# A two-layer hybrid model on one core: the fifth weight group's load on ScalarE's queue, x's norm pair by pair, and the step sizes' logarithm with two silus at an earlier place

## The chip, the cores and the metric

The kernel runs on 1 core of one Trainium2 chip. The metric is the device time of one execution, in microseconds. The engines named here are TensorE (PE, matmuls), VectorE (DVE), ScalarE (ACT), GpSimd (POOL) and SyncE (SP, which issues DMAs).

## What is computed

Two blocks of two layers each on a sequence of 256 tokens of width 1024, all in float32. The change lies in the start of the first block's first layer:

```python
h = rmsnorm(x, attn_norm_g[layer])
proj = h @ w_in[layer]
gm_u, gm_v, ssm_z, ssm_xbc, ssm_dt, da_q, da_k, da_v, gates = split_cols(proj, IN_SIZES)
# mamba2_mixer:
xbc = jax.nn.silu(causal_dwconv(xbc, conv_w, conv_b))          # 1536 channels, 4 taps
xs, bm, cm = split_cols(xbc, (SSM_INNER, SSM_GROUPS * SSM_STATE, SSM_GROUPS * SSM_STATE))
dt = jax.nn.softplus(dt_raw.astype(jnp.float32) + dt_bias.astype(jnp.float32))
y = ssd_scan(xs.reshape(bsz, s, SSM_HEADS, SSM_HEAD_DIM), dt, a_log, ...)
```

After it come the gated scan, a spatial gating, a differential attention, three gated branches, an output projection and a feed-forward net, then the second layer, and then a second block of another build with two layers of its own.

## The kernel before, in words

Weights come in groups of at most 1 MB, numbered through the whole program by q. Each goes through five slots in SBUF: SP loads group q into slot q % 5 of `w_raw` once TensorE is through with group q - 5 (`load`, lines 480 to 492); ScalarE rounds it to fp32r (`high_part`, `w_hi`, three slots); VectorE, and GpSimd for the back halves of the fourth to sixth groups, subtract that from the whole to get the low part (`low_part`, `w_low`). TensorE makes each product from three: high by high, high by low, low by high. All copies of one engine run in the order in which they are written; semaphores order the engines among each other.

The first six groups are the 1536 columns of `ssm_xbc` (`XBC0` to `XBC5`). The first two hold 512 columns by 512 rows each, the others 256 columns by 1024 rows. The first two work on x times the gains, and their results are scaled with the norm afterwards; from the third on TensorE works on the normed x, which VectorE makes in four pairs of 128-row tiles (`normed`, lines 1657 to 1662, two STTs to a pair), ScalarE rounds (`norm_high`, line 1227) and VectorE takes the low part of (`split_low`, line 1747). The third group's high products wait for the pairs one after the other (`high_first`, line 829 on, high products in lines 852 and 853, low ones in line 848).

The first three groups are loaded at the start in two halves each (`first_load`), the fifth and sixth also in two halves (`IN_HALVES`, lines 487 to 490). ScalarE copies the halves of the first three with `front_high` (line 1287) and `back_high` (line 1293). Row steps of 256 columns are packets of 1 KB.

Behind the groups' products come their takers: ScalarE opens a convolution (line 1273), VectorE adds the other three taps (line 1765), ScalarE applies silu in place (`xbc_silu`, line 1337). The step sizes dt go through `dt_sum`, `dt_abs`, `dt_exp` (ScalarE), `dt_one` (VectorE), `dt_ln` (ScalarE) and `dt_finish` (VectorE). Behind the eighth group TensorE opens the scan (`scan_open`, line 944 on): it waits for all six silus, transposes, and then wants the step sizes from `dt_finish` (its last line is 1858). For each group both engines first take its result, then run what the table `early` holds for it, then the weights' copy of the group three further on (`split_behind`), then what the table `after` holds. So behind `XBC5` it is the ninth group's weights that are copied (line 439).

Of the kernel before, what the change touches and what calls it, by code (L numbers as in the profile page):

```python
# [42 lines left out]
def build_program(nc, t_in, out):  # L43
# [100 lines left out]
    with ctx:  # L144
# [333 lines left out]
        def _(sp):  # L478
            def load(b, i, n, source):
                q = at_group(b, i, n)  # L480
                sp.wait_ge(group_done, q + 1)
                sp.sem_inc(loads_cleared, 1)
                place = group_view(raw, q % LOW, GROUPS[q][3])
                if isinstance(source, list):
                    for h, part in enumerate(source):
                        sp.dma_start(place[:, :, 256 * h:256 * h + 256], part).then_inc(w_loaded[q % LOW], 16)
                elif q in IN_HALVES:
                    cut = FRONT[KD]
                    sp.dma_start(place[:, 0:cut, :], source[:, 0:cut, :]).then_inc(step("w_front_in4" if q == 4 else "w_front_in0"), 16)  # L489
                    sp.dma_start(place[:, cut:, :], source[:, cut:, :]).then_inc(w_loaded[q % LOW], 16)  # L490
                else:
                    sp.dma_start(place, source).then_inc(w_loaded[q % LOW], 16)
# [669 lines left out]
        def _(act):  # L1162
# [132 lines left out]
            def first_high(q):  # L1295

                front_high(q)
                back_high(q)

            x_squares(1, 0, 0, 0)  # L1300
            act.wait_ge(step("first_gains_in"), 16)
            xg_high(1, 0, 0, 0)
            xg_high(1, 0, 0, 1)
            first_high(0)
            x_squares(1, 0, 0, 1)
            for i in range(LAYERS):
# [4 lines left out]
                if i == 0:  # L1311
                    norm_root(1, i, 0)
                    first_high(1)
                    front_high(at_group(1, 0, 2))
                    norm_high(1, i, 0, A_H, range(0, 2))
                    back_high(at_group(1, 0, 2))
                    norm_high(1, i, 0, A_H, range(2, PAIRS))
                    act.wait_ge(step("cols_in"), 16)
# [78 lines left out]
                def yc_high():  # L1397
                    act.wait_ge(step("o_turned"), i + 1)
                    A(ahi[:, A_YC:A_YC + 4, :], pA.rearrange("p a (j t) -> p (a j) t", t=S), ACT.Copy).then_inc(step("yc_hi"), 1)

                early = dict(GA2=qk_copy, BB1=yc_high)
                after = dict(
                    XBC1=lambda: xbc_silu(0), XBC2=lambda: xbc_silu(1), XBC3=lambda: xbc_silu(2),
                    XBC4=dt_exp, XBC5=lambda: (dt_ln(), xbc_silu(3), xbc_silu(4), xbc_silu(5)),
                    QK2=lambda: (lam_exp(), rows_exp(0, 0)), V0=lambda: rows_exp(0, 1),
# [219 lines left out]
        def _(dve):  # L1625
# [74 lines left out]
            def norm(b, i, which, a0, late):  # L1700
# [6 lines left out]
                if (b, i, which) == (1, 0, 0):  # L1707
                    first_low(1, lambda: norm_rstd(1))
                    for c in range(2):
                        for p in (2 * c, 2 * c + 1):  # L1710
                            normed(b, which, p)
                        for p in (2 * c, 2 * c + 1):
                            split_low("h_hi", p + 1, slice(a0 + 2 * p, a0 + 2 * p + 2), h32[:, 2 * p:2 * p + 2, :], "h_ready")
                    low_part(V, at_group(b, i, at_name[b][late]))
# [106 lines left out]
            for i in range(LAYERS):  # L1821
# [229 lines left out]
                def yc_low():  # L2051
                    split_low("yc_hi", i + 1, slice(A_YC, A_YC + 4), pA.rearrange("p a (j t) -> p (a j) t", t=S), "yc_ready")

                early = dict(
                    XBC2=dt_sum, XBC5=dt_finish, QK0=lambda: (run_split(), chunk_open(0)), QK2=lambda: seg(0, 0), V0=lambda: (y_take(0, 0), seg(0, 1)),
                    Z0=lambda: y_take(0, 1), Z1=lambda: chunk_open(1), Z2=lambda: seg(1, 0),
# [3 lines left out]
                after = dict(  # L2060
                    XBC3=dt_abs, XBC4=dt_one, QK1=lam_sums,
                    QK2=lambda: (dec_mul(0, 0), lam_value()), V0=lambda: dec_mul(0, 1), Z2=lambda: dec_mul(1, 0),
# [415 lines left out]
```

## Time and profile before

| | us |
|---|---|
| median of 3 runs | 1808.0 (1807.98 to 1808.39) |
| the profiled execution | 1808.69 |
| its span in the profile | 1806.6 |
| TensorE busy | 1795.3 (99% of the span) |
| VectorE busy | 1389.9 (77%) |
| ScalarE busy | 1043.7 (58%) |

A busy TensorE is not TensorE at its peak: ends of matmuls are modelled. What it loses is read from waits, and from the distance between the starts of its instructions. The granted clock was 0.999 of full speed.

### The profile page before, as it was taken

To read this page: it belongs to the slowest core of one execution; us is meant where nothing else is said; L and a number is where in the kernel's file an instruction comes from. 1 tells how busy PE (TensorE), PEld (TensorE's weight loads), DVE (VectorE), ACT (ScalarE), POOL (GpSimd) and SP (SyncE) were. 2 spreads that over 40 slices of the span, in tenths; PEclk is the share of its full clock that TensorE was granted. 3 is DMA by queue.
4 is the path that set the end of the run, shared out by engine and by line. 5 is a ranking of instruction groups with operands and counts; after the bars stand their busy time and mean duration, and the time that the engine had idled before them with its cause. 6 is when DMAs were issued, how large, how long until landed. Compare 5 with 4: busy or idle time off the path is not lost.

```text
span 1806.6 us, 25876 instructions
## 1 busy us (share of the span) xinstructions
PE 1795.3 (99%) x10122; PEld 1563.6 (87%) x10122; DVE 1389.9 (77%) x2056; ACT 1043.7 (58%) x1293; POOL 18.4 (1%) x45
## 2 busy tenths in 40 slices
PE   9999999999999999999999999999999999999998
PEld 8888889888988888998888888898889888889887
DVE  7978887997697888799867756679957765578974
ACT  6657646775564874577645456555544456556543
POOL 1000000000000000000000000000000000000000
PEclk9999999999999999999999999999999999999999
DMA  9976556655988665555555565555556565555553
GB/s 222 212 163 157 175 181 194 202 190 186 182 157 171 159 175 184 166 188 189 197 183 191 174 195 183 182 167 193 191 178 200 179 192 188 174 182 183 193 180 105
DMA packets 255056, 327.99 MB, mean 182 GB/s; under 512 B 26004, under 2 KB 169632, under 8 KB 254936
## 3 DMA queue, kind: packets, MB, share of 16 engines
q1 hardware_dynamic: 254672, 326.00, 61.3%
q8 instruction: 80, 1.31, 0.3%
q14 instruction: 40, 0.33, 0.1%
q10 hardware_dynamic: 264, 0.35, 0.1%
HBM read 325.23 MB, written 1.09 MB: 181 GB/s over the span
## 4 chain that ended last, share of the span: by engine, by line
PE 95%; SPq 2%; DMA 1%; DVE 1%; ACT 0%; issue 0%; DVEq 0%; ACTq 0%
PE psum L736 21%; PE psum L675 16%; PE psum L677 15%; PE psum L676 15%; PE psum L747 11%; PE psum L663 6%; PE psum L783 5%; DMA w_raw<-in_w_in 1%; PE psum L895 1%; SPq L489 1%; PE psum L977 0%; PE psum L1138 0%; PE psum L1118 0%; PE psum L1125 0%; PE psum L686 0%; PE psum L1116 0%
## 5 line engine op out<-in xcount | busy, mean ns | idle before, releaser
L439 ACT ACTIVATE w_hi<-w_raw 128x2048 fp32r<-128x2048 f32 (+2 forms) x307 | 570.3, 1858 | 282.7 <-PE psum L677 244.6
L416 DVE TENSOR_TENSOR w_low<-w_raw,w_hi 128x1024 fp32r<-128x1024 f32 (+1 forms) x310 | 374.7, 1209 | 228.8 <-ACT w_hi L439 221.5
L675 PE MATMUL psum<-w_hi,act 128*128 128x512 f32 x1248 | 492.5, 395 | 0.0
L677 PE MATMUL psum<-w_hi,act 128*128 128x512 f32 x1248 | 486.4, 390 | 0.0
L676 PE MATMUL psum<-w_low,act 128*128 128x512 f32 x1248 | 486.0, 389 | 0.0
L736 PE MATMUL psum<-act,w_hi 128*128 128x512 f32 x1664 | 391.5, 390 | 0.0
L736 PEld LDWEIGHTS psum<-act,w_hi 128*128 128x128 f32 x1664 | 308.0, 188 | 62.0 <-DVE xbc L2345 0.5
L420 DVE TENSOR_TENSOR w_low<-w_raw,w_hi 128x1024 fp32r<-128x1024 f32 (+2 forms) x307 | 360.6, 1174 | 0.0
L677 PEld LDWEIGHTS psum<-w_hi,act 128*128 128x128 f32 x1248 | 234.2, 188 | 49.3
L675 PEld LDWEIGHTS psum<-w_hi,act 128*128 128x128 f32 x1248 | 234.5, 188 | 47.8 <-ACT gates L1256 0.8
L676 PEld LDWEIGHTS psum<-w_low,act 128*128 128x128 f32 x1248 | 234.6, 188 | 46.5
L747 PEld LDWEIGHTS psum<-act,w_low 128*128 128x128 f32 x1664 | 208.7, 191 | 5.5
L747 PE MATMUL psum<-act,w_low 128*128 128x256 f32 x1664 | 210.6, 283 | 0.0
L663 PE MATMUL psum<-act,w_hi 128*128 128x256 f32 x576 | 105.7, 285 | 0.3 <-DVE act L1747 0.2
L783 PE MATMUL psum<-act,w_hi 128*128 128x256 f32 x576 | 104.8, 284 | 0.0
L1765 DVE SCALAR_TENSOR_TENSOR tmp<-tmp,cols 128x255 f32<-128x255 f32 x216 | 94.9, 481 | 11.9 <-issue 6.5
L663 PEld LDWEIGHTS psum<-act,w_hi 128*128 128x128 f32 x576 | 89.7, 191 | 1.7 <-DVE act L1747 0.9
L783 PEld LDWEIGHTS psum<-act,w_hi 128*128 128x128 f32 x576 | 90.2, 192 | 0.5
L1227 ACT ACTIVATE act<-tmp 128x512 fp32r<-128x512 f32 x76 | 47.6, 627 | 73.5 <-DVE tmp L2156 33.3
L1469 ACT ACTIVATE tmp<-tmp 128x512 f32<-128x512 f32 x44 | 27.9, 633 | 93.7 <-DVEq L2139 69.8
L783 PE MATMUL psum<-act,w_low 128*128 128x256 f32 x288 | 81.5, 283 | 0.0
L663 PE MATMUL psum<-act,w_low 128*128 128x256 f32 x288 | 81.4, 283 | 0.0
(288 smaller groups left out, 1584.4 us busy)
## 6 DMA issues: line engine op xcount, KB each, us to landing
w_raw<-in_w_in SPq DMA_DIRECT2D x119, 1024.0 KB, 6.0
w_raw<-in_w_up SPq DMA_DIRECT2D x40, 1024.0 KB, 5.1
w_raw<-in_ffn_w_up SPq DMA_DIRECT2D x36, 1024.0 KB, 5.0
w_raw<-in_ffn_w_down SPq DMA_DIRECT2D x16, 1024.0 KB, 5.6
w_raw<-in_w_down SPq DMA_DIRECT2D x16, 1024.0 KB, 5.0
w_raw<-in_w_branch_b SPq DMA_DIRECT2D x8, 1024.0 KB, 5.0
w_raw<-in_w_out SPq DMA_DIRECT2D x8, 1024.0 KB, 5.0
w_raw<-in_ffn_w_up SPq DMA_DIRECT2D x16, 512.0 KB, 4.7
```

The source lines that it names most:

```text
L416: dve.tensor_tensor(lo[:, 0:cut, :], of[:, 0:cut, :], hi[:, 0:cut, :], ALU.subtract).then_inc(w_lo_front, 1)
L420: dve.tensor_tensor(lo[:, cut:, :], of[:, cut:, :], hi[:, cut:, :], ALU.subtract).then_inc(w_lo_back, 1)
L439: act.activation(group_view(whi, q % HIGH, g), group_view(raw, q % LOW, g), ACT.Copy).then_inc(w_hi, 1)
L663: last = mm(o, held, moved, start=start and k == ks[0] and m == 0, stop=stop and k == ks[-1] and m == 2, skip_group_check=shared)
L675: mm(o, xh, hi[:, k, :], start=g["opens"] and k == 0, stop=False)
L676: mm(o, xh, lo[:, k, :], start=False, stop=False)
L677: last = mm(o, xl, hi[:, k, :], start=False, stop=g["closes"] > 0 and k == g["kt"] - 1)
L736: last = mm(o, hi[:, k, f], both[:, g["tile"] + k, :, :], start=k == 0 and not low_first, stop=k == g["kt"] - 1 and low_first, skip_group_ ...
L747: last = mm(o[:, 1, :], lo[:, k, f], ahi[:, g["tile"] + k, :], start=k == 0 and low_first, stop=k == g["kt"] - 1 and not low_first, skip_g ...
L783: last = mm(o, held, moved, start=(half, t, k, m) == (0, 0, 0, 0), stop=half == 1 and k == 3 and m == 2, skip_group_check=True)
L1227: A(ahi[:, tiles, :], src, ACT.Copy).then_inc(step(done), 1)
L1765: last = STT(dst[t][:, o], src[:, s], col(b, wkey, tiles[t] * taps + tap), dst[t][:, o], ALU.mult, ALU.add)
```

## The change

It has three parts, all in the first layer of the first block.

1. The fifth group (`XBC4`, q = 4, 1 MB) is no longer loaded by SP in `load` but by ScalarE (`fifth_load`), in the same two halves: the first behind the copy of the first group, the second between the front and back copies of the second group. SP still waits and counts for it in `load`, and goes on to the step weights (`dtw`) and the sixth group.
2. x's norm: VectorE makes pair 0 and pair 1, then takes the low part of pair 0, makes pair 2, takes the low part of pair 1, and so on, where it made two pairs and took two low parts. ScalarE rounds pair 0 ahead of the third group's front copy, and pairs 1 and 2 ahead of its back copy.
3. The steps' logarithm and the silus of the fourth and fifth groups run on ScalarE ahead of the ninth group's weights instead of behind them, and `dt_one` on VectorE ahead of the eighth group's low parts.

```diff
--- before.py
+++ after.py
@@ -484,6 +484,8 @@
                 if isinstance(source, list):
                     for h, part in enumerate(source):
                         sp.dma_start(place[:, :, 256 * h:256 * h + 256], part).then_inc(w_loaded[q % LOW], 16)
+                elif q == IN_HALVES[0]:
+                    pass
                 elif q in IN_HALVES:
                     cut = FRONT[KD]
                     sp.dma_start(place[:, 0:cut, :], source[:, 0:cut, :]).then_inc(step("w_front_in4" if q == 4 else "w_front_in0"), 16)
@@ -1297,11 +1299,21 @@
                 front_high(q)
                 back_high(q)
 
+            def fifth_load(part):
+
+                q, cut = IN_HALVES[0], FRONT[KD]
+                of, at = weight_source(1, 0, G1[q]), group_view(raw, q, G1[q])
+                if part:
+                    act.dma_start(at[:, cut:, :], of[:, cut:, :]).then_inc(w_loaded[q], 16)
+                else:
+                    act.dma_start(at[:, 0:cut, :], of[:, 0:cut, :]).then_inc(step("w_front_in4"), 16)
+
             x_squares(1, 0, 0, 0)
             act.wait_ge(step("first_gains_in"), 16)
             xg_high(1, 0, 0, 0)
             xg_high(1, 0, 0, 1)
             first_high(0)
+            fifth_load(0)
             x_squares(1, 0, 0, 1)
             for i in range(LAYERS):
                 if i:
@@ -1310,11 +1322,14 @@
                 xg_high(1, i, 0, 3)
                 if i == 0:
                     norm_root(1, i, 0)
-                    first_high(1)
+                    front_high(1)
+                    fifth_load(1)
+                    back_high(1)
+                    norm_high(1, i, 0, A_H, range(0, 1))
                     front_high(at_group(1, 0, 2))
-                    norm_high(1, i, 0, A_H, range(0, 2))
+                    norm_high(1, i, 0, A_H, range(1, 3))
                     back_high(at_group(1, 0, 2))
-                    norm_high(1, i, 0, A_H, range(2, PAIRS))
+                    norm_high(1, i, 0, A_H, range(3, PAIRS))
                     act.wait_ge(step("cols_in"), 16)
                 else:
                     split_late(1, i, "XBC2")
@@ -1399,9 +1414,11 @@
                     A(ahi[:, A_YC:A_YC + 4, :], pA.rearrange("p a (j t) -> p (a j) t", t=S), ACT.Copy).then_inc(step("yc_hi"), 1)
 
                 early = dict(GA2=qk_copy, BB1=yc_high)
+                if i == 0:
+                    early["XBC5"] = lambda: (dt_ln(), xbc_silu(3), xbc_silu(4))
                 after = dict(
                     XBC1=lambda: xbc_silu(0), XBC2=lambda: xbc_silu(1), XBC3=lambda: xbc_silu(2),
-                    XBC4=dt_exp, XBC5=lambda: (dt_ln(), xbc_silu(3), xbc_silu(4), xbc_silu(5)),
+                    XBC4=dt_exp, XBC5=lambda: (dt_ln(), xbc_silu(3), xbc_silu(4), xbc_silu(5)) if i else xbc_silu(5),
                     QK2=lambda: (lam_exp(), rows_exp(0, 0)), V0=lambda: rows_exp(0, 1),
                     Z2=lambda: rows_exp(1, 0), GV0=lambda: rows_exp(1, 1), GV1=gm_square, GU0=qk_square,
                     GU1=lambda: small_root(i, "qk_sums", qs, 64, "small_root"),
@@ -1706,11 +1723,11 @@
                 rstd_of("root", layer(b, i) * 2 + (which + 1), rstd, "rstd_ready")
                 if (b, i, which) == (1, 0, 0):
                     first_low(1, lambda: norm_rstd(1))
-                    for c in range(2):
-                        for p in (2 * c, 2 * c + 1):
-                            normed(b, which, p)
-                        for p in (2 * c, 2 * c + 1):
-                            split_low("h_hi", p + 1, slice(a0 + 2 * p, a0 + 2 * p + 2), h32[:, 2 * p:2 * p + 2, :], "h_ready")
+                    normed(b, which, 0)
+                    for p in range(PAIRS):
+                        if p + 1 < PAIRS:
+                            normed(b, which, p + 1)
+                        split_low("h_hi", p + 1, slice(a0 + 2 * p, a0 + 2 * p + 2), h32[:, 2 * p:2 * p + 2, :], "h_ready")
                     low_part(V, at_group(b, i, at_name[b][late]))
                     return
                 else:
@@ -2052,13 +2069,13 @@
                     split_low("yc_hi", i + 1, slice(A_YC, A_YC + 4), pA.rearrange("p a (j t) -> p (a j) t", t=S), "yc_ready")
 
                 early = dict(
-                    XBC2=dt_sum, XBC5=dt_finish, QK0=lambda: (run_split(), chunk_open(0)), QK2=lambda: seg(0, 0), V0=lambda: (y_take(0, 0), seg(0, 1)),
+                    XBC2=dt_sum, XBC4=lambda: None if i else dt_one(), XBC5=dt_finish, QK0=lambda: (run_split(), chunk_open(0)), QK2=lambda: seg(0, 0), V0=lambda: (y_take(0, 0), seg(0, 1)),
                     Z0=lambda: y_take(0, 1), Z1=lambda: chunk_open(1), Z2=lambda: seg(1, 0),
                     GV0=lambda: (y_take(1, 0), seg(1, 1)), GU0=lambda: (y_take(1, 1), gm_norm()), GU1=gm_out,
                     GA0=qk_norm, GA1=qk_rope, GA3=lambda: attn_max(0), GB1=lambda: wT_copy(0), GB2=lambda: o_take(0),
                     GB3=lambda: attn_max(1), GC0=lambda: attn_weights(1), GC3=lambda: wT_copy(1), BA0=lambda: o_take(1), BB2=yc_low)
                 after = dict(
-                    XBC3=dt_abs, XBC4=dt_one, QK1=lam_sums,
+                    XBC3=dt_abs, XBC4=lambda: dt_one() if i else None, QK1=lam_sums,
                     QK2=lambda: (dec_mul(0, 0), lam_value()), V0=lambda: dec_mul(0, 1), Z2=lambda: dec_mul(1, 0),
                     GV0=lambda: dec_mul(1, 1), GU0=qk_sums,
                     GA1=yz, GB1=yb_sums, GB3=yb_low,
```

ScalarE around the first copies, before (rows of `w_hi<-w_raw` copy weights, `act<-tmp` rounds the normed x):

```order
L1293 ACTIVATE w_hi<-w_raw 128x1024 [waits w_loaded0]
L1178 ACTIVATE tmp,small<-x 128x512 [waits x_added,x_right_in]
...
L1287 ACTIVATE w_hi<-w_raw 128x1024 [waits w_front_in1]
L1293 ACTIVATE w_hi<-w_raw 128x1024 [waits w_loaded1]
L1287 ACTIVATE w_hi<-w_raw 128x1024 [waits w_front_in2]
L1227 ACTIVATE act<-tmp 128x2x256 [waits h32_ready] x2
L1293 ACTIVATE w_hi<-w_raw 128x1024 [waits w_loaded2]
L1227 ACTIVATE act<-tmp 128x2x256 [waits h32_ready] x2
```

And now:

```order
L1295 ACTIVATE w_hi<-w_raw 128x1024 [waits w_loaded0]
L1309 DMA w_raw<-in_w_in 128x4x256
L1180 ACTIVATE tmp,small<-x 128x512 [waits x_added,x_right_in]
...
L1289 ACTIVATE w_hi<-w_raw 128x1024 [waits w_front_in1]
L1307 DMA w_raw<-in_w_in 128x4x256
L1295 ACTIVATE w_hi<-w_raw 128x1024 [waits w_loaded1]
L1229 ACTIVATE act<-tmp 128x2x256 [waits h32_ready]
L1289 ACTIVATE w_hi<-w_raw 128x1024 [waits w_front_in2]
L1229 ACTIVATE act<-tmp 128x2x256 [waits h32_ready] x2
L1295 ACTIVATE w_hi<-w_raw 128x1024 [waits w_loaded2]
L1229 ACTIVATE act<-tmp 128x2x256 [waits h32_ready]
```

Two issues came in, and the roundings of the normed x moved up between the weight copies. VectorE at the norm, before (`tmp<-psum,cols,rstd_all` norms, `act<-tmp,act` takes the low part):

```order
L1678 TENSOR_TENSOR w_low<-w_raw,w_hi 128x1024 [waits w_hi]
L1661 SCALAR_TENSOR_TENSOR tmp<-psum,cols,rstd_all 128x256 x4
L1747 TENSOR_TENSOR act<-tmp,act 128x2x256 [waits h_hi] x2
L1661 SCALAR_TENSOR_TENSOR tmp<-psum,cols,rstd_all 128x256 x4
L1747 TENSOR_TENSOR act<-tmp,act 128x2x256 [waits h_hi] x2
```

And now:

```order
L1695 TENSOR_TENSOR w_low<-w_raw,w_hi 128x1024 [waits w_hi]
L1678 SCALAR_TENSOR_TENSOR tmp<-psum,cols,rstd_all 128x256 x4
L1764 TENSOR_TENSOR act<-tmp,act 128x2x256 [waits h_hi]
L1678 SCALAR_TENSOR_TENSOR tmp<-psum,cols,rstd_all 128x256 x2
L1764 TENSOR_TENSOR act<-tmp,act 128x2x256 [waits h_hi]
L1678 SCALAR_TENSOR_TENSOR tmp<-psum,cols,rstd_all 128x256 x2
L1764 TENSOR_TENSOR act<-tmp,act 128x2x256 [waits h_hi] x2
```

The third pair's STTs now stand between the first two low parts. ScalarE from the eighth group's weights to the tenth's, before (line 1332 is the logarithm, 1337 silu, 439 a weights' copy):

```order
L1273 ACTIVATE xbc<-psum,cols 128x256
L439 ACTIVATE w_hi<-w_raw 128x2048 [waits group_done,w_loaded3]
L1332 ACT_TABLE_LOAD
L1332 ACTIVATE small<-small 128x32 [waits dt_inputs]
L1337 ACT_TABLE_LOAD
L1337 ACTIVATE xbc<-xbc 128x512 [waits xbc_conv] x3
L439 ACTIVATE w_hi<-w_raw 128x2048 [waits group_done,w_loaded4]
```

And now:

```order
L1275 ACTIVATE xbc<-psum,cols 128x256
L1347 ACT_TABLE_LOAD
L1347 ACTIVATE small<-small 128x32 [waits dt_inputs]
L1352 ACT_TABLE_LOAD
L1352 ACTIVATE xbc<-xbc 128x512 [waits xbc_conv] x2
L439 ACTIVATE w_hi<-w_raw 128x2048 [waits group_done,w_loaded3]
L1352 ACTIVATE xbc<-xbc 128x512 [waits xbc_conv]
L439 ACTIVATE w_hi<-w_raw 128x2048 [waits group_done,w_loaded4]
```

The ninth group's weights are now behind two table loads, the logarithm and two silus. TensorE's order is the same in both kernels.

## Rows read from the trace of the kernel before

**Rows 1.** Windows: stretch, length, busy PE, PEld, DVE, ACT, POOL; clock, DMA share, GB/s:

```profile
66.00:1790.00 1724.00, 1723.68 (x9660) 1500.17 (x9660) 1331.69 (x1945) 995.22 (x1220) 7.27 (x31) 1.00 0.61 181
```

**Rows 2.** Waits of TensorE from 9.9 to 66 us (total, times, longest):

```profile
PE psum L944 <- ACT xbc L1337: 1.4, 1, 1.4
PE psum L852 <- DVE act L1747: 1.0, 2, 0.6
```

**Rows 3.** Timeline of TensorE (start, duration in us) around the third group:

```profile
21.79 0.28 PE L800 MATMUL psum<-act,w_hi 128*128 128x256 f32 x1
...
21.91 1.12 PE L797 MATMUL psum<-act,w_low 128*128 128x256 f32 x8
...
23.45 0.36 PE L852 MATMUL psum<-act,w_hi 128*128 128x256 f32 x1 [0.42 <-DVE act L1747]
...
28.45 0.40 PE L848 MATMUL psum<-act,w_low 128*128 128x256 f32 x2
```

**Rows 4.** Timeline of ScalarE, 17 to 38 us:

```profile
17.68 1.06 ACT L1293 ACTIVATE w_hi<-w_raw 128x1024 fp32r<-128x1024 f32 x1 [0.80 <-DMA w_raw<-in_w_in]
...
21.00 1.06 ACT L1287 ACTIVATE w_hi<-w_raw 128x1024 fp32r<-128x1024 f32 x1 [2.25 <-DMA w_raw<-in_w_in]
...
21.96 1.13 ACT L1227 ACTIVATE act<-tmp 128x512 fp32r<-128x512 f32 x2
...
23.00 1.04 ACT L1293 ACTIVATE w_hi<-w_raw 128x1024 fp32r<-128x1024 f32 x1
...
26.79 1.92 ACT L439 ACTIVATE w_hi<-w_raw 128x2048 fp32r<-128x2048 f32 x1 [0.66 <-DMA w_raw<-in_w_in]
...
36.14 1.06 ACT L435 ACTIVATE w_hi<-w_raw 128x1024 fp32r<-128x1024 f32 x1 [2.04 <-DMA w_raw<-in_w_in]
```

**Rows 5.** Timeline of VectorE, 19 to 24 us:

```profile
19.92 1.65 DVE L1661 SCALAR_TENSOR_TENSOR tmp<-psum,cols,rstd_all 128x256 f32<-128x256 f32 x4
...
22.61 1.29 DVE L1747 TENSOR_TENSOR act<-tmp,act 128x512 fp32r<-128x512 f32 x2 [1.04 <-ACT act L1227]
```

**Rows 6.** Timeline of ScalarE, 53 to 63 us:

```profile
53.49 1.00 ACT L1273 ACTIVATE xbc<-psum,cols 128x256 f32<-128x256 f32 x2
...
56.54 1.92 ACT L439 ACTIVATE w_hi<-w_raw 128x2048 fp32r<-128x2048 f32 x1 [2.04 <-DMA w_raw<-in_w_in]
...
58.47 1.28 ACT L1332 ACT_TABLE_LOAD   x1
...
61.31 1.67 ACT L1337 ACTIVATE xbc<-xbc 128x512 f32<-128x512 f32 x3
```

**Rows 7.** Timeline of VectorE, 51 to 62 us:

```profile
51.70 2.75 DVE L1765 SCALAR_TENSOR_TENSOR xbc<-psum,cols,xbc 128x255 f32<-128x255 f32 x6
...
57.18 2.75 DVE L1765 SCALAR_TENSOR_TENSOR xbc<-psum,cols,xbc 128x255 f32<-128x255 f32 x6
...
61.59 0.23 DVE L1858 COPY gates<-small 128x128 f32<-128x128 f32 x1
```

**Rows 8.** Timeline of TensorE, 61 to 64 us:

```profile
61.26 0.39 PE L677 MATMUL psum<-w_hi,act 128*128 128x512 f32 x1
...
63.03 0.71 PE L944 MATMUL psum<-xbc 128*128 128x128 f32 x4 [1.39 <-ACT xbc L1337]
```

**Rows 9.** Timeline of the issuing queues (duration is that of the issue):

```profile
0.73 0.41 ACTq L1278 DMA_DIRECT2D qkv<-in_rel_bias  x1
...
14.65 4.70 SPq L489 DMA_DIRECT2D w_raw<-in_w_in  x1
```

**Rows 10.** Transfer issued at 13.34 us (KB each, us from issue to landing):

```profile
w_raw<-in_w_in SPq DMA_DIRECT2D x1, 1024.0 KB, 13.4
```

**Rows 11.** Busy time by stretch, columns as in the first group:

```profile
14.00:24.00 10.00, 9.58 (x80) 9.30 (x78) 7.81 (x17) 6.94 (x13) 0.00 (x0) 1.00 1.04 269
...
20.00:25.00 5.00, 4.58 (x38) 4.41 (x37) 3.96 (x10) 3.33 (x5) 0.00 (x0) 1.00 1.04 324
...
26.00:31.00 5.00, 4.78 (x38) 4.62 (x39) 4.73 (x7) 3.28 (x5) 2.22 (x1) 1.00 0.97 71
```

## The prediction

> **What bounds the kernel now.** I read the busy times by stretch first: from 66 to 1790 us TensorE (the matmul engine) is busy 1723.68 of 1724 us [rows 1]. Nothing that the change touches there can save time; what it saves or costs before 66 us is carried to the end unchanged. Next the waits of TensorE before 66 us: 1.4 us for ScalarE's silu (line 1337, waited for by the transposes of line 944), and 1.0 us in two waits for VectorE's low parts of the normed x (line 1747) [rows 2]. Then the timelines around these two, since a wait row leaves out the start-up behind it. A high or low product starts 0.12 us after the one before it (21.79 to 21.91), so the eight products at 21.91 end their turn at 22.87; the third group's high products start at 23.45, and its low ones at 28.45 [rows 3]. There are 32 high products, 32 x 0.12 = 3.84 us. So 28.45 - 22.87 - 3.84 = **1.74 us** are lost around the norm. At the other place the last product at 61.26 has its turn (0.23) over at 61.49, and the transposes start at 63.03 [rows 8]: **1.54 us**. Together 3.28 us: the change cannot save more than that, whatever it does to the loads.
>
> **Part 1, the norm pair by pair.** Nothing is added or removed: four pairs still take two STTs and one subtraction on VectorE and one copy on ScalarE each. A pair's STTs take 1.65 / 2 = 0.83 us, its subtraction about 0.65 [rows 5], its copy about 0.57 [rows 4]. Before, the first copy is behind the front copy of the third group's weights (21.00, which waited 2.25 us for its load), runs at 21.96, and VectorE idles until 22.61 [rows 4, 5]. Now, if the loads land as before: pair 0's STTs end at 20.75, its copy at 21.4, the front copy of the weights at 22.5, pair 0 is whole at 22.2, so TensorE starts at 22.87. VectorE goes on with pair 2 (to 23.05), while ScalarE copies pair 1 (23.1); pair 1 is whole at 23.75, and TensorE, through pair 0 after 4 x 0.12 at 23.35, waits 0.4. Pair 2 is whole at 25.25, when TensorE arrives (23.75 + 12 x 0.12 = 25.2). Pair 3: STTs to 24.6, whole at 26.05, against 25.7: 0.35 us. The high products end at 22.87 + 3.84 + 0.75, with start-up after a wait some 27.6: **0.8 us** gained of the 1.74. The weights' back half (copied at 23.00 before) is now behind the copies of pairs 1 and 2 and ready at 24.8, in time for 25.2.
>
> **Part 2, logarithm and two silus.** Before, ScalarE ends the sixth group's opening at 54.49, waits 2.04 us for the ninth group's weights, copies them (56.54 to 58.46), loads a table (1.28), takes the logarithm (some 0.2), loads a table again, and does three silus from 61.31 to 62.98 [rows 6]. Now `dt_one` on VectorE comes right behind the convolution that ends at 51.70 + 2.75 = 54.45 [rows 7], so the logarithm has its input by about 54.7. Table 54.5 to 55.8, logarithm to 56.0, table to 57.3, two silus to 58.4, in time that was mostly the wait for the load. The weights' copy moves from 58.46 to 58.4 + 1.92 = 60.3; what wants it is VectorE, which is at the sixth convolution until 57.18 + 2.75 = 59.93 and at the step sizes until 61.8 (61.59 + 0.23) [rows 7], so nobody waits for that. The last silu runs 60.3 to 60.95. TensorE arrives at 61.49: the **1.54 us** go. What is late next is the step sizes at 61.8, which TensorE wants only after twelve small products of some 0.12 us, 1.4 us after its start, at 62.9. If TensorE came 0.8 us earlier (60.7) it would wait 0.25 us for the silu, so the two parts are worth 0.8 + 1.54 - 0.25 = 2.1 us together at best.
>
> **Part 3, the fifth group's load.** The same 1 MB in two halves, at another time and on another queue. (a) Issue: SP spent 4.70 us on the first half behind its own backlog, ScalarE 0.41 us on an empty queue [rows 9]. ScalarE's queue is empty at both new places, so I take 0.41 us each; they lie ahead of x's second half and ahead of the second group's back copy, both of which then wait for a load anyway. The upper bound, 4.70 us each, is a rival below. (b) Bytes: the first half now starts before x's second half is in, the second at about 16.9 us (17.68 - 0.80, where the second group's front copy ended, [rows 4]), beside the second to fourth groups instead of behind them. From 14 to 24 us the DMA engines are busy throughout (share 1.04) and move 269 GB/s [rows 11]; 1.05 MB more has to go through before the fourth group is in, or nearly. The price is the extra lateness of the fourth group. It lands at 13.34 + 13.4 = 26.74 now [rows 10] and is copied by 28.71 [rows 4]; TensorE comes to it at 28.45 + 16 x 0.12 = 30.37, with part 1 at 29.6. Bounds: nothing, if the two queues together fill gaps that one leaves; and 9.4 us, the time from the fourth group's landing to the end of the fifth's (26.74 to 36.14, [rows 4]), if the fifth's slow packets (71 GB/s from 26 to 31 us, [rows 11]) hold up the others one by one. Between them: at 269 GB/s for all, 1.05 / 0.269 = +3.9 us; at 324 GB/s, which the stretch from 20 to 25 us shows with the same kind of rows of 1 KB [rows 11], 2.69 + 1.05 = 3.74 MB in 11.5 instead of 10 us, **+1.5 us**. I take the last: it is the rate of the stretch that lies nearest in time and in kind of row, and the mean of 269 has slower pieces in which packets from another place of the tensor have a fair chance to fill in. Then the fourth group lands at 28.3, is copied by 30.2, and TensorE starts it at 30.2: 0.15 us of part 1's gain is left. The gain of an early fifth group itself is nil: it was copied by 36.14 + 1.06 = 37.2, and TensorE wanted its back half at 30.37 + 64 x 0.12 = 38.05.
>
> The DMA page of the Trainium skill (DMA: Bandwidth & Descriptors, section on issuing engines that are not separate DMA queues) says that DMAs of several engines interleave on the same 16 DMA engines, and that spreading them saves only issue time. By that rule nothing fills in, and the load would cost 3.2 us (1.05 MB at 324 GB/s) rather than 1.5: +1.7 on the sum. It speaks against this part of the change; no row of before shows two queues full at once, so the trace can't decide.
>
> **Sum.** Against the profiled execution (1808.69 us, span 1806.6): -0.15 - 1.54 = -1.7, 1807.0. The median of the runs lies 0.7 us lower: **1806.3 us**.
>
> **Rivals.** (A) The load costs nothing: -2.1 us, 1805.9. For it: DMA rates vary from 71 to 324 GB/s while always busy, so more packets in flight may help. (B) The bytes simply add at the mean rate: fourth group +3.9 us, landing 30.6, copied 32.6, TensorE 2.2 us late against before, minus 1.54: +0.7, **1808.7**. (C) Slower: each DMA engine takes turns between the two queues, and the fifth group's slow packets halve or worse what the second to fourth groups get. At the upper bound the fourth group lands at 36.1, is copied by 38.1, and TensorE starts it 7.7 us late; minus 1.54 is +6.2, 1814.2. It decides from a lateness of the fourth group above 1.66 + 1.54 = 3.2 us, and is over 0.2% from 6.8 us. (The same page, section on queues and rings, has each DMA engine go round the queues packet by packet, which is what (C) needs.) (D) ScalarE is held at its own issue while SP's queue is full, up to 4.70 us once or twice; x's second half or the second group's back copy is late by that. The second group's back copy ends at 17.68 + 1.06 = 18.74 [rows 4] and is wanted 24 products ahead of 22.87, at 19.99: 1.25 us to spare, so 4.70 - 1.25 - 1.54 = +1.9 us for one, and with x's second half, which has next to nothing to spare, about +6. (E) The silus come earlier but VectorE's step sizes hold the scan: then only the 1.54 becomes less, at worst 0, 1807.9.
>
> **How the numbers follow.** Forecast (lateness of the fourth group 0.5 to 2.5 us) 0.40; A 0.17; B 0.22; C 0.12, of which half over 0.2%; D 0.06, most of it; E 0.03. 0.2%, about 3.6 us, is what I take the measurement to tell from no change. Faster by more than that is beyond the 3.28 us that can be saved: 0.03, for what the profile doesn't show. Slower: half of C, most of D and a tail of B, 0.14. Same: 0.83. The range runs from A with 0.4 us below it (1805.5) to the middle of C (1811.0).
>
> **What would show it.** Right: TensorE's wait for silu gone or under 0.3 us; the third group's high products in under 5 us; the fourth group's copy starting between 27 and 29 us; ScalarE's two issues under 1 us each. (B) or (C): ScalarE's front and back copies of the third group wait for loads past 22 and 24 us, the fourth's copy starts at 30 us or later, and TensorE has new waits there for weight copies. (D): an issue of several us in ScalarE's queue. From 66 us on TensorE must still be busy throughout; if new waits stood there, the whole reckoning would be wrong.

## The result: slower by a quarter of a per cent

| | kernel before | changed kernel |
|---|---|---|
| median (range) | 1808.0 us (1806.91 to 1808.94, 9 runs) | 1812.66 us (1811.63 to 1814.21, 9 runs) |
| ratio, 95% interval | | 1.0025 (1.0017 to 1.0034) |
| profiled execution: time, span | 1808.69, 1806.6 us | 1811.63, 1809.6 us |

The forecast was 1806.3 us with a range to 1811.0; the time went past the upper end, the way of rival (C), slower. The traces explain 3.0 us of the 4.7 us between the medians: the profiled execution of the changed kernel is its fastest run, and that of the kernel before lies 0.7 us above its median. What the longer runs lose beyond that no trace shows.

**Where it was lost.** First the long stretch, which had to stay full (last row; windows of the changed kernel, columns as in [rows 1]):

```profile
20.00:25.00 5.00, 4.51 (x36) 4.19 (x35) 5.00 (x12) 2.73 (x4) 0.00 (x0) 1.00 1.09 207
66.00:1790.00 1724.00, 1723.69 (x9668) 1500.25 (x9667) 1334.73 (x1948) 995.17 (x1222) 9.13 (x32) 1.00 0.61 181
```

It is as full as in [rows 1] (1723.69 of 1724 us), so everything lies ahead of 66 us. There the stretch from 20 to 25 us moves 207 GB/s where [rows 11] had 324, with the DMA engines busy throughout (share 1.09). TensorE's waits from 9.9 to 66 us, against [rows 2]:

```profile
PE psum L854 <- ACT w_hi L1295: 2.7, 1, 2.7
PE psum L801 <- ACT w_hi L1289: 1.0, 1, 1.0
PE psum L854 <- DVE act L1764: 0.7, 2, 0.5
PE psum L854 <- ACT w_hi L439: 0.6, 1, 0.6
```

The second row is not new. [rows 2] leave out the row of the same wait before, for the second group's front copy:

```profile
PE psum L799 <- ACT w_hi L1287: 0.9, 1, 0.9
```

The wait for silu is gone; a wait of 2.7 us for the back half of the third group's weights has come, and one of 0.6 us for the fourth group's. ScalarE, who copies them, shows what they hang on (timeline, 21 to 34 us; compare [rows 4]):

```profile
21.44 0.63 ACT L1229 ACTIVATE act<-tmp 128x512 fp32r<-128x512 f32 x1 [2.08 <-DVE tmp L1678]
21.97 1.05 ACT L1289 ACTIVATE w_hi<-w_raw 128x1024 fp32r<-128x1024 f32 x1
...
27.59 1.06 ACT L1295 ACTIVATE w_hi<-w_raw 128x1024 fp32r<-128x1024 f32 x1 [3.34 <-DMA w_raw<-in_w_in]
...
33.18 1.91 ACT L439 ACTIVATE w_hi<-w_raw 128x2048 fp32r<-128x2048 f32 x1 [4.02 <-issue]
```

The third group's back half is copied at 27.59 instead of 23.00, the fourth group at 33.18 instead of 26.79. The row at 33.18 names "issue", but the transfer issued at 13.31 us says what it was:

```profile
w_raw<-in_w_in SPq DMA_DIRECT2D x1, 1024.0 KB, 19.8
```

13.31 + 19.8 = 33.1: **6.4 us later** than 26.74 [rows 10]. TensorE starts the fourth group at 35.15 instead of 30.37 (+4.8) and the scan's transposes at 66.02 instead of 63.03 (+3.0, since the silu's wait that is gone took back 1.5); the span is 3.0 us longer. TensorE around the wait:

```profile
25.74 0.28 PE L855 MATMUL psum<-act,w_hi 128*128 128x256 f32 x1
28.70 0.44 PE L854 MATMUL psum<-act,w_hi 128*128 128x256 f32 x1 [2.68 <-ACT w_hi L1295]
...
30.96 0.41 PE L854 MATMUL psum<-act,w_hi 128*128 128x256 f32 x1
31.18 0.41 PE L855 MATMUL psum<-act,w_hi 128*128 128x256 f32 x1
...
35.15 0.38 PE L854 MATMUL psum<-act,w_hi 128*128 128x256 f32 x1 [0.57 <-ACT w_hi L439]
...
66.02 0.60 PE L946 MATMUL psum<-xbc 128*128 128x128 f32 x4
```

After the wait the products start 0.21 us apart (30.96 to 31.18) instead of 0.12. The windows show the granted clock beside it (last three columns: granted clock, DMA share, GB/s): after a stretch in which TensorE had next to no work, from 26 to 28.7 us, it falls to its lower level (0.50, 1.2 GHz of 2.4).

```profile
26.00:28.00 2.00, 0.02 (x1) 0.00 (x0) 0.00 (x0) 0.41 (x1) 0.00 (x0) 1.00 1.01 281
28.00:30.00 2.00, 1.14 (x5) 0.85 (x5) 0.80 (x2) 1.16 (x2) 0.00 (x0) 0.72 0.86 247
30.00:32.00 2.00, 2.00 (x9) 2.00 (x10) 2.00 (x2) 0.00 (x0) 0.00 (x0) 0.50 1.05 184
```

**Two queues in one stretch.** The DMA queues of the changed kernel from 22 to 24 us (packets, MB, share of the 16 engines' time); q1 carries SyncE's transfers, q10 ScalarE's:

```profile
q10 hardware_dynamic: 166, 0.17, 79.0%
q1 hardware_dynamic: 163, 0.16, 24.2%
```

As many packets of the one as of the other, nearly all of 1 KB, but one of q10 takes on the mean 0.790 x 32 us / 166 = 0.152 us of an engine (32 us are 16 engines for 2 us), one of q1 0.047. From 20 to 22 us the counts are 283 and 283. Had q10's been as short, the same packets would have taken half the time (0.094 instead of 0.199 us for a pair). This is the reading that the experiments had to test: turn by turn, with slow packets on one side.

### The profile page after: what moved, and what is told of

It is laid out like the page before. It is cut to its first block, busy times and chain, and to the rows that moved or that the text cites. A ratio compares the mean times of both kernels' runs of the same rounds, so it can differ in the third digit from the quotient of the medians.

```text
span 1809.6 us, 25878 instructions
## 1 busy us (share of the span) xinstructions
PE 1796.6 (99%) x10122; PEld 1564.9 (86%) x10122; DVE 1388.9 (77%) x2056; ACT 1043.2 (58%) x1293; POOL 19.2 (1%) x45
## 3 DMA queue, kind: packets, MB, share of 16 engines
HBM read 325.23 MB, written 1.09 MB: 180 GB/s over the span
## 4 chain that ended last, share of the span: by engine, by line
PE 96%; DVE 2%; DMA 1%; SPq 1%; issue 0%; ACT 0%; DVEq 0%; ACTq 0%
PE psum L738 21%; PE psum L677 16%; PE psum L679 16%; PE psum L678 16%; PE psum L749 11%; PE psum L665 6%; PE psum L785 4%; DMA w_raw<-in_w_in 1%; PE psum L897 1%; DVE tmp L1678 1%; PE psum L979 0%; PE psum L1140 0%; PE psum L1120 0%; PE psum L688 0%; PE psum L1127 0%; PE psum L1118 0%
```

## The experiments

All are compared with the kernel before, run on the same chip beside them. The kernel before had 1807.2 to 1807.7 us in these batches. The changed kernel was not run again beside them, so a comparison with it goes by the ratios to the kernel before.

### The parts alone

`e1_norm_silu` is the changed kernel with the load back on SyncE's queue; `e2_load`, `e3_silu` and `e4_norm` are the kernel before with one part each. The edit of the first:

```diff
-                elif q == IN_HALVES[0]:
-                    pass
...
-            fifth_load(0)
...
-                    front_high(1)
-                    fifth_load(1)
-                    back_high(1)
+                    first_high(1)
```

> The changed kernel with the fifth group's load back on SP, where it was; norm pair by pair, logarithm and two silus early. My theory (the load alone costs: its packets take turns with those of the third and fourth groups, and make the fourth land 6.4 us later) expects 2.1 us less than before, about 1805.9: the fourth group lands at about 26.7 us again, TensorE starts it at 29.6 instead of 30.4, no wait for silu over 0.3 us. The rival (the new order on ScalarE and VectorE costs by itself) expects it at or above 1808.

> The kernel before with only the fifth group's load moved to ScalarE's queue. My theory expects the whole loss: fourth group copied at about 35 us, TensorE 4.8 us late there. ScalarE's wait for the ninth group's load (2.0 us before) is then gone, so the 1.5 us wait for silu goes as well even in the old order: +3.2 us in the profile, time like the changed kernel's, 1811.5 to 1813. The rival (the new orders cost) expects under 1809.

> The kernel before with only the logarithm and two silus early. By my sum -1.5 us, about 1806.5: TensorE starts the scan's transposes at 61.5 instead of 63.0 us. If the step sizes on VectorE hold the scan instead, 0.

> The kernel before with only the norm pair by pair. TensorE should be 0.8 us early from the third group's end to 61 us, but the scan's start hangs on the ninth group's load (copied at 56.54 us when it lands), two table loads and three silus on ScalarE, so the 0.8 us should turn into a longer wait for silu (about 2.2 us): 0, 1808.0. If the norm's gain is carried through, -0.8.

| kernel | median, us | ratio to before (95%) | span | scan's transposes start |
|---|---|---|---|---|
| before | | | 1806.6 | 63.03 |
| norm and silu | 1806.69 | 0.9996 (0.9987 to 1.0005) | 1804.8 | 61.01 |
| load alone | 1813.18 | 1.0029 (1.0019 to 1.004) | 1811.5 | 67.93 |
| silu alone | 1807.04 | 0.9996 (0.9987 to 1.0005) | 1804.1 | 60.65 |
| norm alone | 1807.28 | 0.9999 (0.999 to 1.0008) | 1806.1 | 62.36 |

The load alone carries the whole loss; without it the change costs nothing and perhaps gains (by spans 1.8 us, by medians 0.8; the interval holds no change). Norm and silu together stand 6.0 us below the changed kernel by medians, 5.2 by the ratios (0.9996 and 1.0025). Silu alone has the same ratio, so no run tells which of the two is better. The load alone came out a little above what was expected (1813.18 against at most 1813), norm and silu 0.8 us above (1806.69 against 1805.9).

In norm and silu the third group's low products start at 27.54 (28.45 in [rows 3], 27.6 forecast), and the transposes follow the last product without a wait (timelines of TensorE):

```profile
27.54 1.24 PE L848 MATMUL psum<-act,w_low 128*128 128x256 f32 x9
...
60.78 0.39 PE L677 MATMUL psum<-w_hi,act 128*128 128x512 f32 x1
61.01 0.60 PE L944 MATMUL psum<-xbc 128*128 128x128 f32 x4
```

With norm alone the gain of 1.0 us at 27.48 shrinks to 0.7 at the scan, which still waits for the silu; that hangs on the ninth group's weights and not on TensorE's pace (waits of TensorE; timeline of ScalarE):

```profile
PE psum L944 <- ACT xbc L1347: 1.2, 1, 1.2
```
```profile
55.86 1.92 ACT L439 ACTIVATE w_hi<-w_raw 128x2048 fp32r<-128x2048 f32 x1 [1.96 <-DMA w_raw<-in_w_in]
```

In its profiled execution the load alone is worse than the changed kernel, 1.9 us at the transposes: all of the third group's second half waits (ScalarE; then TensorE's waits; then windows).

```profile
29.08 1.06 ACT L1295 ACTIVATE w_hi<-w_raw 128x1024 fp32r<-128x1024 f32 x1 [5.20 <-DMA w_raw<-in_w_in]
```
```profile
PE psum L854 <- DVE act L1761: 5.8, 2, 5.1
```
```profile
31.00:33.00 2.00, 1.47 (x7) 1.50 (x8) 2.00 (x3) 0.31 (x2) 0.00 (x0) 0.50 0.96 213
33.00:35.00 2.00, 2.00 (x11) 2.00 (x11) 1.91 (x4) 1.89 (x2) 0.14 (x1) 0.50 0.97 211
```

The wait row blames VectorE's low part of x; VectorE had to wait for ScalarE's copy of pairs 2 and 3, which stood behind the weights' copy at 29.08, and that for the transfer. Here the low clock costs at the end: the fourth group is copied by 32.87 + 1.92 = 34.8, but TensorE, at 1.2 GHz, comes to it only at 37.15.

### Is it the place in time: the load behind the third group

The changed kernel with both halves issued by ScalarE behind the third group's back copy, at 23.4 and 23.8 us.

```diff
-            fifth_load(0)
...
-                    fifth_load(1)
...
                     back_high(at_group(1, 0, 2))
+                    fifth_load(0)
+                    fifth_load(1)
```

> The changed kernel with the fifth group still loaded from ScalarE's queue in two parts, but both issued behind the third group's back copy (about 24.7 us) instead of at 11.8 and 16.0. If what costs is that its packets run beside those of the third and fourth groups, the loss is gone: fourth group landed at about 27 us, time as with the load on SP (1806.7, at most 1807.7). If ScalarE's queue is what costs (its packets are served worse, or its issue), it stays near 1811, or the fifth group itself comes too late for TensorE at 36 us.

Measured 1812.82 us, ratio 1.0029 (1.0018 to 1.0039): the loss stays, and this was a miss. The third and fourth groups are in time again (fourth copied at 25.63), but now the fifth group itself is late (ScalarE, then TensorE's waits):

```profile
33.81 1.06 ACT L433 ACTIVATE w_hi<-w_raw 128x1024 fp32r<-128x1024 f32 x1 [2.78 <-DMA w_raw<-in_w_in]
40.45 1.06 ACT L435 ACTIVATE w_hi<-w_raw 128x1024 fp32r<-128x1024 f32 x1 [5.58 <-DMA w_raw<-in_w_in]
```
```profile
PE psum L854 <- ACT w_hi L435: 4.0, 1, 4.0
```

In the kernel before its back half was copied at 36.14 [rows 4], with no second queue beside it. Part of the 4.3 us may be the later issue (23.4 us against 14.65); that the rest comes from the turns is argued, not shown. Moving the load later moves the loss from the fourth group to the fifth.

### Is it the second queue: the load in line

The fifth group on SyncE's queue between the second and the third group: the same early place, no second queue.

```diff
...
             first_load(1)
+            of4, at4 = weight_source(1, 0, G1[4]), group_view(raw, 4, G1[4])
+            sp.dma_start(at4[:, 0:4, :], of4[:, 0:4, :]).then_inc(step("w_front_in4"), 16)
+            sp.dma_start(at4[:, 4:, :], of4[:, 4:, :]).then_inc(w_loaded[4], 16)
             first_load(2)
...
```

> The changed kernel with the fifth group's two halves on SP again, but issued between the second and the third group, so in one line instead of turn by turn. All of its bytes are then ahead of the third group: third group's front landing at about 28 to 30 us instead of 21.7, fourth group at 33 to 36. I expect it slower than the changed kernel, 1814 to 1817. If the second queue itself were the cause, it would be faster than the changed kernel.

Measured 1815.14 us, ratio 1.0044 (1.003 to 1.0057). In line the third group waits for the whole of the fifth (ScalarE; TensorE's waits):

```profile
30.13 1.06 ACT L1292 ACTIVATE w_hi<-w_raw 128x1024 fp32r<-128x1024 f32 x1 [8.10 <-DMA w_raw<-in_w_in]
```
```profile
PE psum L857 <- issue: 7.4, 1, 7.4
```

So the early load is not cheaper on one queue than on two (1.0044 against 1.0025, with only four runs here); what costs is to have these bytes ahead of those of the third and fourth groups. The row of 18 to 24 us, when the fifth group's packets were read, shows them slow here too, with their own weights and no second queue: 125 GB/s with the DMA engines busy throughout.

```profile
18.00:24.00 6.00, 5.84 (x49) 5.63 (x48) 5.47 (x10) 1.34 (x2) 0.00 (x0) 1.00 1.00 125
```

How much of the cost is the bytes and how much the slow packets is still open.

### Bytes or slow packets

A first attempt let the early load read the fourth group's columns (the fifth group's products are then made from wrong weights).

```diff
-                of, at = weight_source(1, 0, G1[q]), group_view(raw, q, G1[q])
+                of, at = weight_source(1, 0, G1[q - 1]), group_view(raw, q, G1[q])
```

> The changed kernel, but the fifth group's two loads read the fourth group's 256 columns instead of its own (so the fifth group's products are made from wrong weights). Same bytes, same packets of 1 KB, same queue and places. If the slow packets of the fifth group's own columns (0.2 us each before, 71 GB/s) are what holds up the others in turn, the fourth group lands only 3 to 4 us later than before instead of 6.4, at about 30 us, and the time falls by 2 to 3 us, to about 1809.5. If bytes alone count, it stays at 1812.7.

Measured 1816.87 us (four runs, 1813.13 to 1817.04), ratio 1.0048 (1.0034 to 1.0062), against both expectations. The third group's back half did come earlier (copied at 25.34 instead of 27.59), but the fourth group came at 36.01, and TensorE waited 6.7 us for it. From 30 to 32 us only 91 GB/s moved at a DMA share of 0.73:

```profile
30.00:32.00 2.00, 1.31 (x11) 1.11 (x10) 1.22 (x2) 0.00 (x0) 0.00 (x0) 1.00 0.73 91
```

Both queues read the same addresses here within a few microseconds, which no other kernel does, so it doesn't tell the theories apart; why those reads were slow stays open.

The clean form reads another weight tensor: packets of the same size and number, same queue, same places, but no address that another load reads in this stretch.

```diff
-                of, at = weight_source(1, 0, G1[q]), group_view(raw, q, G1[q])
+                of, at = C["w_up_2"][0:1, :, 0:256].rearrange("a (k p) n -> p (a k) n", p=P), group_view(raw, q, G1[q])
```

> The changed kernel, but the two loads of the fifth weight group on ScalarE's queue read 1024 rows x 256 columns of another weight tensor (w_up_2): the same 1 KB packets, the same number of them, the same queue, the same places of issue. The fifth group's products therefore use wrong weights; nothing else is left out. Theory 1 (the fifth group's own columns are read in slow packets, and each DMA engine takes turns between the two queues, so that these hold up the third and fourth groups): the new packets last some 50 ns like all others, the fourth group lands 3 to 4 us earlier than in the changed kernel (at about 29.5 instead of 33.1), the wait for the third group's back half (2.7 us) shrinks below 1 us, and the time falls by 2 to 3 us to 1809.5 to 1810.5. Theory 2 (512 KB ahead of the fourth group cost what they cost, whatever their columns): no change, 1812 to 1813.

Measured **1808.69 us**, ratio 1.0008 (0.9999 to 1.0017): 4.0 us below the changed kernel by medians, 3.4 by spans, 3.1 by the ratios, a little more than the 2 to 3 us expected. The queues from 22 to 24 us, for which the changed kernel had 166 and 163 packets:

```profile
q1 hardware_dynamic: 394, 0.39, 61.8%
q10 hardware_dynamic: 321, 0.32, 46.0%
```

Now a packet takes 0.46 x 32 / 321 = 0.046 us on q10 and 0.050 on q1, and more than twice as many go through (715 against 329). The fourth group, and TensorE's start on it:

```profile
29.94 1.91 ACT L439 ACTIVATE w_hi<-w_raw 128x2048 fp32r<-128x2048 f32 x1 [2.90 <-issue]
```
```profile
31.90 0.39 PE L854 MATMUL psum<-act,w_hi 128*128 128x256 f32 x1 [0.47 <-ACT w_hi L439]
```

It is issued at 13.45 and takes 16.4 us: in at 29.9, 3.1 us later than before the change, where the real columns made it 6.4. So of the lateness **3.1 us are the bytes and 3.3 the slow packets**. Each figure is from one execution: the fourth group's copy starts between 25.5 and 27.7 us in the traces of the kernels whose early loads are as before (26.79 in [rows 4]), so they hold to about 1 us. By the ratios the bytes cost 2.2 us (1.0008 against 0.9996) and the slow packets 3.1. With the load moved, the step weights' 64 KB in small packets also follow the fourth group directly on SyncE's queue; no run has the one without the other, and what they add to the 3.1 us is not known.

The same exchange in the kernel before, with no second queue (its fifth group read from the other tensor, with wrong products):

```diff
                     cut = FRONT[KD]
+                    if q == 4:
+                        source = C["w_up_2"][0:1, :, 0:256].rearrange("a (k p) n -> p (a k) n", p=P)
```

> The kernel before, with the fifth weight group read on SyncE's queue as there, but from another weight tensor (w_up_2) in packets of the same size; its products use wrong weights. It measures the slowness of the columns by itself, with no second queue. Theory 1: the two halves of the fifth group, which land 9.4 us after the fourth group in the kernel before, land 3 to 4 us after it, and the 71 GB/s of the stretch 26 to 31 become over 150. Theory 2 (the stretch is slow for another reason than the columns, such as the many issues of SyncE there): it stays at 8 us or more. Time in both cases 1806 to 1809, since no wait of TensorE hangs on these loads.

A single execution, 1806.58 us. Windows of this kernel, for which [rows 11] has 71 GB/s, and its transfers issued at 19.58 and 15.19 us (the median of both is 11.7, that of the first half alone 13.2, so the second took 10.2):

```profile
26.00:31.00 5.00, 5.00 (x41) 4.82 (x42) 4.82 (x6) 3.52 (x5) 1.89 (x1) 1.00 0.80 180
```
```profile
w_raw<-in_w_up SPq DMA_DIRECT2D x2, 512.0 KB, 11.7
```

The fourth group lands at 27.0, the fifth complete at 29.8: 2.8 us for what took 9.4. The fifth group's own columns were slow on ScalarE's queue, in line on SyncE's, and at their old place, and the other tensor's on neither queue: the slowness goes with the addresses. There is more: the ninth group's weights were copied at 53.33 with no wait (56.54 after 2.04 us in [rows 6]), and the transposes started at 60.77 with no wait for silu, though nothing of parts 1 and 2 is in this kernel.

```profile
53.33 1.91 ACT L439 ACTIVATE w_hi<-w_raw 128x2048 fp32r<-128x2048 f32 x1
```

The wait that part 2 removes looks thus, by this one execution, like a late consequence of the slow columns, handed down the queue from 36 to 56 us.

### The clock

The changed kernel with twelve idle products ahead of the third group's back half, so that TensorE works through the wait (the trace has them as 24 instructions, 2.84 us in all).

```diff
+                            if n == 2:
+                                for _ in range(12):
+                                    mm(PJ[:, 4, 384:512], ones[:, :], ones[:, :], start=True, stop=True)
```

> The changed kernel with 12 idle products of 128 columns on TensorE (about 2.7 us) ahead of the third group's back half, in the wait for its weights, so that TensorE isn't idle there. In the changed kernel its products after that wait start 0.21 us apart instead of 0.12, at a granted clock of 0.50, some 1.7 us in all. In the profiled run that was hidden behind the fourth group's landing at 33.1 us, so by that run 0; in the profile with the load alone the third group's end set the fourth's start, and 1.5 to 2.3 us hung on the clock. Taken over the runs I expect 0.5 to 1.5 us less than the changed kernel, 1811.2 to 1812.2; if the clock plays no part, 1812.7 or a little more.

Measured 1811.34 us, but ratio 1.0028 (1.0016 to 1.0039), which is no lower than the changed kernel's 1.0025; six of the seven runs lie between 1810.9 and 1812.5 us, one at 1816.44. By the median the expectation was met, by the ratio it was not: the runs don't decide it. The clock stays at its upper level, and the products are 0.12 us apart again:

```profile
30.00:32.00 2.00, 1.49 (x13) 1.42 (x13) 2.00 (x3) 0.00 (x0) 0.00 (x0) 1.00 1.05 193
```

TensorE starts the fourth group when its weights are ready (34.17, copied by 32.20 + 1.92 = 34.12), 1.0 us earlier than in the changed kernel, mostly because this execution's weights landed 1.0 us earlier; at the transposes 0.3 us of that are left (65.75), and the span is the same 1809.6 us. In the changed kernel TensorE was ready at 32.51 + 2.07 = 34.6, its weights at 33.18 + 1.91 = 35.1: in that execution the low clock is hidden behind the late weights, unlike in the load alone. Whether it is in the longer runs is not shown.

## The prediction, point by point

1. **What bounds the kernel** held: the stretch from 66 us on is full in both, and what is lost before is carried on. (+3.0 at the transposes, +3.0 in the span.) The list of waits before 66 us was short of one, 0.9 us for the second group's front copy (line 799); so the 3.28 us were not all that was lost there.
2. **Part 1, 0.8 us**: right. The low products start at 27.54 (norm and silu) and 27.48 (norm alone) against a forecast of 27.6; before, 28.45.
3. **Part 2, 1.54 us, no one waits for the moved copy**: the mechanism was right. The wait is gone wherever the part is in. The bound for the two parts together, 2.1 us, met a measured 2.0 at the transposes (63.03 to 61.01) and 1.8 in the span, but in part by luck: the 0.25 us of waiting for silu that the sum takes off did not come, and two waits of 0.2 us for VectorE's low parts (line 416) did. Silu alone moved the transposes by 2.4 us, more than the 1.54 the part can give; in its execution the early loads landed sooner, and 0.5 us were won before the part's place (low products at 27.95 instead of 28.45). By medians the two parts are worth 0.8 us, and not to be told from none.
4. **Part 3 (a), the issue at 0.41 us each**: right, and (D) with it wrong. The two issues on ScalarE's queue:

```profile
11.78 0.40 ACTq L1309 DMA_DIRECT2D w_raw<-in_w_in  x1
...
16.00 0.39 ACTq L1307 DMA_DIRECT2D w_raw<-in_w_in  x1
```

5. **Part 3 (b), the bytes: the step that failed.** The lateness of the fourth group was taken as +1.5 us between bounds of 0 and 9.4; it was +6.4. It failed twice. First, "packets from another place of the tensor have a fair chance to fill in" was a hope: the +1.5 lets not only the new 1.05 MB but also the 2.69 MB already there run at 324 GB/s, and the 1.7 us taken off that way did not come. With fast packets the same megabyte cost 3.1 us, as 1.05 MB at the 324 GB/s of [rows 11] would, 3.2 us, with nothing filled in. The Trainium skill (DMA: Bandwidth & Descriptors, section on issuing engines that are not separate DMA queues) says that DMAs issued by several engines interleave on the same 16 DMA engines and save only issue time. The runs agree with it; the prediction quoted it and then priced below it. Second, the 71 GB/s from 26 to 31 us [rows 11] was in hand, a property of the columns that the change moves forward, and it was used only for the far bound. The slow packets went with the load, and they added another 3.3 us.
6. **(B)** priced the bytes at +3.9, near to the 3.1 measured for normal packets, and would have ended at 1808.7: the kernel with the other tensor's columns has 1808.69. That the two agree so closely is luck, since the kernel before stood at 1807.66 in that batch and not at 1808.0. **(C)** was the mechanism. Its sign point, 3.2 us of lateness, was passed by far. At 6.4 its own working gives 6.4 - 1.66 - 1.54 = +3.2, against +3.0 measured in the span. The 166 and 163 packets from 22 to 24 us fit the turns it needed. The Trainium skill (DMA: Bandwidth & Descriptors, section on queues, rings and completion order) says that an engine goes round its queues packet by packet; the equal counts agree, though they don't show how many packets make a turn. Its chance of 0.12 was too low; its top of 9.4 was not reached; at least 282 of the fifth group's 1024 packets, those from 18 to 20 us, were still short (0.415 x 32 / 282 = 0.047 us each):

```profile
q10 hardware_dynamic: 282, 0.29, 41.5%
```

7. **The places to look** named the right signs, all but one: the third group's back copy waited past 24 us and the fourth's came at 30 or later, but its front copy ran at 21.97 with no wait for a load. Not foreseen was the low clock after a long wait, which here was covered and in the load alone was not.

What stays open: why these columns are slow, why the fourth group's were when two queues read them, and what the longer runs of the changed kernel lose beyond the 3.0 us of the trace.

## To carry to other kernels

Before a load is moved, look at what rate the trace shows for that very load: if the stretch that reads it runs at 71 GB/s with the engines busy, its slowness goes with it, and everything beside it pays. Here a second queue added no bandwidth, since the engines were busy; price moved bytes at full length against the slack of the transfer that is wanted next. And judge each part alone: here two parts that cost nothing were bundled with one that cost some 5.

## What the hardware showed beyond that

- **Turns are not by time**: 166 and 163 packets share the engines' time 79 to 24, and 283 and 283 share it 68 to 42. Packets of both queues were of 1 KB, so turns by packet and by bytes can't be told apart here. One queue's slow packets thus lower the other's rate.
- **Slowness that belongs to addresses.** The same tensor, row pitch and packet size gave 46 to 51 ns a packet for the third and fourth groups' columns and 0.15 us for the fifth group's, though not for the 282 read from 18 to 20 us. The sixth group's lie between. With the other tensor's columns on ScalarE's queue, SyncE's queue read mostly them from 30 to 32 us, by the order of issue, at 0.902 x 32 / 344 = 0.084 us each:

```profile
q1 hardware_dynamic: 344, 0.35, 90.2%
```

- **ScalarE's transfer started late.** Issued at 11.78 us, the first half has no packet in the stretch from 14 to 16 us, and 34 from 16 to 18 (first fence 14 to 16, second 16 to 18):

```profile
q1 hardware_dynamic: 159, 0.31, 97.8%
```
```profile
q1 hardware_dynamic: 424, 0.52, 97.8%
q10 hardware_dynamic: 34, 0.03, 4.9%
```

- **A small transfer can hold its issuer longest.** The step weights (64 KB), next on SyncE's queue once the fifth group had left it, took 8.71 us to issue, where they took 1.33 before. That delayed the sixth group's issue (23.41 instead of 22.96) only little.

```profile
14.59 8.71 SPq L506 DMA_DIRECT2D gates<-in_w_in  x1
```
